# The last two expert steps joined to their tokens by TensorE, the other steps' rows gathered beside them

### What does this kernel compute?

```python
def hierarchical_moe(h, wg, bg, we, be, w_gate, w_up, w_down):
    ...                                   # router: a group of 4 experts, then its best 2
    combine = jnp.sum(jax.nn.one_hot(expert_idx, N_EXPERTS_2) * weights[..., None], axis=1)
    a = jnp.einsum("nd,edf->nef", hf, w_gate)
    b = jnp.einsum("nd,edf->nef", hf, w_up)
    u = jax.nn.silu(a) * b * combine[..., None]
    return jnp.einsum("nef,efd->nd", u, w_down)

    # second_block, at its end
    x = x + hierarchical_moe(rmsnorm_2(x, norm_moe_g[l]), ...)
    return rmsnorm_2(x, norm_final_g)
```

### What does the change do?

The rows of steps 10 and 11 (`LATE`) no longer go to memory. They stay in the two buffers `ybuf`, and PE multiplies them from the left by a matrix of 128 rows x 512 tokens that holds a token's weight where the row is the token's, and zero elsewhere. DVE forms these two matrices in step 0 with tokens on the partitions (`late_weights`), PE turns them in steps 3 and 4 (`turn_late`), DVE copies them out (`late_rows`). The products (`join`, 16 of them, two banks for each tile of tokens) add up over the two steps in PSUM and DVE adds them to the token rows (`add_late`).

The gathers wait only for the stores of steps 0 to 9, and for PE's last turn of input rows, since they now land where such rows lay (`y_in` in `x_flat` and `R6`). The rows of steps 10 and 11 in `y_rows`, which gathers still read, are zeroed near the start by four more fills of 256 KB. `out_tok` moves to another place.

```diff
+LATE = (NQUAD - 2, NQUAD - 1)
...
-        y_in = [ring[:, a, :].rearrange("p (t d) -> p t d", t=TT) for a in range(2)]
+        y_in = [a.rearrange("p (t d) -> p t d", t=TT) for a in (x_flat, R6[:, :])]
...
 # ACT
-                    act.wait_ge(sem("rows_blank"), 16 * NQUAD)
+                    act.wait_ge(sem("rows_blank"), 16 * (NQUAD + NSLOT))
...
             def y_out(q):
...
+                if q == 1:
+                    act.wait_ge(*reached("late_hits", 2))
                 for half in range(2):
                     ...
+                if q in LATE:
+                    return
...
             for t in range(TT):
-                act.wait_ge(*reached("out_sum", 2 * t + 2))
+                act.wait_ge(*reached("out_sum", 2 * TT + 2 * t + 2))
...
 # DVE
+            def late_weights(i):
+                step(nc.vector.tensor_scalar(late_pos, pos_in, -float(BLK * LATE[i]), None, ALU.add))
+                for a, rows in enumerate((late_hits[i], late_other)):
+                    step(nc.vector.tensor_tensor(rows.rearrange("p t (c r) -> p t c r", c=NSLOT), in_block, late_pos[:, a, :, :].unsqueeze(3).broadcast_to([P, TT, NSLOT, BLK]),
+                                                 ALU.is_equal))
+                    tt(rows, rows, wt2[:, a, :].unsqueeze(2).broadcast_to([P, TT, P]), ALU.mult)
+                nc.vector.tensor_tensor(late_hits[i], late_hits[i], late_other, ALU.add).then_inc(sem("late_hits"), 1)
...
                 hidden(q)
+                if q == 0:
+                    for i in range(2):
+                        late_weights(i)
+                if q in (3, 4):
+                    dve.wait_ge(*reached("late_mm", q - 2))
+                    nc.vector.tensor_copy(late_rows[q - 3], PS[4][:, :]).then_inc(sem("late_rows"), 1)
...
+            def add_late(t):
+                dve.wait_ge(*reached("out_sum", 2 * t + 2))
+                for half in range(2):
+                    dst = x_tok2[:, t, 512 * half:512 * (half + 1)]
+                    dve.wait_ge(*reached("join_mm", 2 * t + half + 1))
+                    nc.vector.tensor_tensor(dst, dst, PS[2 * t + half][:, :], ALU.add).then_inc(sem("out_sum"), 1)
...
             for t in range(TT):
                 add_experts(t)
+            for t in range(TT):
+                add_late(t)
                 if t:
                     scale_out(t - 1)
             scale_out(TT - 1)
...
 # POOL
+            for c in range(NSLOT):
+                nc.gpsimd.dma_start(late_part[c, BLK * LATE[0]:BLK * NQUAD, :], row_zeros[0:2 * BLK, :]).then_inc(sem("rows_blank"), 16)
...
             for a in range(2):
-                pool.wait_ge(sem(f"y_out{a}"), 16 * NSLOT * (NQUAD // 2))
+                pool.wait_ge(sem(f"y_out{a}"), 16 * NSLOT * (LATE[0] // 2))
+            pool.wait_ge(sem("q_turn_x"), 2 * NQUAD)
...
 # PE
+            def turn_late(i):
+                pe.wait_ge(*reached("late_hits", 2))
+                if i:
+                    pe.wait_ge(*reached("late_rows", i))
+                for t in range(TT):
+                    ins = nc.tensor.transpose(PS[4][:, 128 * t:128 * (t + 1)], late_hits[i][:, t, :], ident)
+                ins.then_inc(sem("late_mm"), 1)
+
+            def join(i, t):
+                for half in range(2):
+                    ins = nc.tensor.matmul(PS[2 * t + half][:, :], late_rows[i][:, 128 * t:128 * (t + 1)], ybuf[LATE[i] % 2][:, 512 * half:512 * (half + 1)],
+                                           start=(i == 0), stop=(i == 1))
+                    ...
...
                     turn_rows(q + 1)
+                if q in (3, 4):
+                    turn_late(q - 3)
                 if q:
                     down(q - 1)
             turn_hidden(NQUAD - 1)
+            pe.wait_ge(*reached("late_rows", 2))
+            pe.wait_ge(sem("q_xb"), 2 * NQUAD)
+            pe.wait_ge(sem("q_y"), 2 * (LATE[0] + 1))
+            join(0, 0)
             down(NQUAD - 1)
+            join(0, 1)
+            pe.wait_ge(sem("q_y"), 2 * NQUAD)
+            join(1, 0)
+            join(1, 1)
+            for t in (2, 3):
+                for i in range(2):
+                    join(i, t)
```

More of the change, by code:

```diff
@@ L96 @@
     ("k2c_mm", 1), ("pw_mm", 8), ("ab_mm", 8), ("w2o_mm", 4), ("xo_mm", 8), ("rl_mm", 1),
-    ("rank_mm", 1),
+    ("rank_mm", 1), ("late_mm", 2), ("join_mm", 8),
 ]
@@ L107 @@
 VECTOR_STAGES = [("gains1", 2), ("u_fold", 12), ("kw_ev", 16), ("gains2", 1), ("aff_v", 5), ("gain_both", 1), ("router_w", 1), ("glu_s", 2), ("a_s", 2), ("f_v", 5), ("c_v", 1),
-                 ("xtok_v", 8), ("x_ss", 1), ("x_inverse", 1), ("chosen", 1), ("token_slots", 2), ("first_hits", 3), ("block_tables", 1), ("out_sum", 8)]
+                 ("xtok_v", 8), ("x_ss", 1), ("x_inverse", 1), ("chosen", 1), ("token_slots", 2), ("first_hits", 3), ("block_tables", 1), ("late_hits", 2), ("late_rows", 2), ("out_sum", 16)]
 def bases(stages):
@@ L407, in build @@
         x_ss4, x_std4, x_rstd4 = (tokg[:, 48 + TT * i:48 + TT * (i + 1)] for i in range(3))
-        y_in = [ring[:, a, :].rearrange("p (t d) -> p t d", t=TT) for a in range(2)]
+        y_in = [a.rearrange("p (t d) -> p t d", t=TT) for a in (x_flat, R6[:, :])]
+        late_hits = [R7[:, 3072 + T * i:3072 + T * (i + 1)].rearrange("p (t s) -> p t s", t=TT) for i in range(2)]
+        late_other = SM[:, 2048:2048 + T].rearrange("p (t s) -> p t s", t=TT)
+        late_rows = [SM[:, 2048 + T * i:2048 + T * (i + 1)] for i in range(2)]
+        late_pos = R7[:, 2288:2288 + 2 * TT * NSLOT].rearrange("p (a t c) -> p a t c", a=2, c=NSLOT)
         last_sq = SM[:, 0:1024]
-        out_tok = R7[:, 0:4096].rearrange("p (t d) -> p t d", t=TT)
+        out_tok = R14[:, 0:4096].rearrange("p (t d) -> p t d", t=TT)
         out_ss = tokg[:, 16:16 + TT]
@@ L1917, in _ @@
                 nc.gpsimd.dma_start(x_rows[P * q:P * (q + 1), :], row_zeros).then_inc(sem("rows_blank"), 16)
-            pool.wait_ge(sem("rows_blank"), 16 * NQUAD)
+            late_part = y_rows.rearrange("(c q r) d -> c (q r) d", c=NSLOT, q=NQUAD)
+            for c in range(NSLOT):
+                nc.gpsimd.dma_start(late_part[c, BLK * LATE[0]:BLK * NQUAD, :], row_zeros[0:2 * BLK, :]).then_inc(sem("rows_blank"), 16)
+            pool.wait_ge(sem("rows_blank"), 16 * (NQUAD + NSLOT))
             for a in range(2):
@@ L2662, in down @@
                     ins.then_inc(sem("down_halves"), 1)
+            def turn_late(i):
[9 more added lines that the diff above has]
+                                           start=(i == 0), stop=(i == 1))
+                    if i == 1:
+                        ins.then_inc(sem("join_mm"), 1)
             for name, value in (("xtok_v", 2 * TT), ("x_sq", 2 * TT), ("thin_ev", 5), ("g_v", 2), ("token_slots", 2)):
```

### What did one profiled run look like?

The page is one execution under the profiler, slowest core; times in us unless marked ns, Lnnn a source line. Parts: engine busy times, 40 slices in busy tenths (PEclk is TensorE's granted clock), DMA queues, the critical chain, the costliest instruction groups (busy, mean ns, idle before and its releaser), DMA issues. The chain is left out here.

```text
span 1880.4 us, 20270 instructions
## 1 busy us (share of the span) xinstructions
PE 1717.4 (91%) x8099; PEld 879.7 (47%) x8099; DVE 617.8 (33%) x1164; ACT 398.4 (21%) x731; POOL 23.9 (1%) x34
## 2 busy tenths in 40 slices
PE   6998999999989999999999999999899998767882
PEld 4544455456846443444344334433458634433441
DVE  4604503554525011111110239835243413500113
ACT  5112113432112100101000030136511022300112
POOL 0100000000000000000000000000000000100001
PEclk9998999999999999999999999999999999888996
DMA  9711175111322999999999912211022131399955
GB/s 367 252 49 45 67 259 188 45 68 45 135 90 107 407 419 425 423 420 421 422 426 420 382 60 90 90 45 45 1 90 77 60 132 68 138 301 359 313 203 188
DMA packets 91824, 382.65 MB, mean 203 GB/s; under 512 B 10644, under 2 KB 10980, under 8 KB 76644
## 3 DMA queue, kind: packets, MB, share of 16 engines
q1 hardware_dynamic: 82084, 350.14, 48.0%
q10 hardware_dynamic: 5632, 16.78, 2.8%
q0 software_dynamic: 4032, 14.68, 2.0%
HBM read 466.51 MB, written 18.87 MB: 258 GB/s over the span
## 5 line engine op out<-in xcount | busy, mean ns | idle before, releaser
L1945 PE MATMUL bank<-H,weight_slots 128*128 128x512 f32 (+1 forms) x768 | 317.3, 572 | 4.7 <-ACT H L734 2.9
L1945 PEld LDWEIGHTS bank<-H,weight_slots 128*128 128x128 f32 x768 | 149.4, 196 | 165.9 <-issue 159.1
L1945 PE MATMUL bank<-R,weight_slots 128*128 128x512 f32 x448 | 194.9, 594 | 0.8 <-DVE R L1727 0.8
L2313 PE MATMUL bank<-weight_slots,SM 128*64 128x512 f32 x640 | 144.0, 595 | 9.4 <-DMA weight_slots<-in_w_up_e 9.4
L1945 PEld LDWEIGHTS bank<-R,weight_slots 128*128 128x128 f32 x448 | 84.5, 190 | 105.9 <-issue 104.1
L2647 PE MATMUL bank<-weight_slots,SM 128*32 128x256 f32 x1536 | 100.0, 419 | 36.3 <-DMA weight_slots<-in_expert_w_gate 23.0
L2341 PE MATMUL bank<-weight_slots,SM 128*64 128x512 f32 x384 | 114.9, 610 | 3.4 <-DMA weight_slots<-in_w_down_e 3.4
L1945 PE MATMUL bank<-R 128*128 128x128 f32 (+2 forms) x784 | 105.7, 290 | 9.7 <-DVE R L1842 6.2
L1945 PEld LDWEIGHTS bank<-R 128*128 128x128 f32 x784 | 96.8, 199 | 13.2 <-DVE R L1839 6.3
L2313 PEld LDWEIGHTS bank<-weight_slots,SM 128*64 128x64 f32 x640 | 45.5, 137 | 104.1 <-issue 84.0
L2647 PEld LDWEIGHTS bank<-weight_slots,SM 128*32 128x32 f32 x1536 | 54.2, 120 | 81.8 <-issue 43.3
(11 more groups left out here) (447 smaller groups left out, 1858.7 us busy)
## 6 DMA issues: line engine op xcount, KB each, us to landing
weight_slots<-in_expert_w_gate SPq DMA_DIRECT2D x51, 1024.0 KB
weight_slots<-in_expert_w_up SPq DMA_DIRECT2D x51, 1024.0 KB
R<-in_expert_w_down SPq DMA_DIRECT2D x51, 1024.0 KB
weight_slots<-in_w_up_e SPq DMA_DIRECT2D x24, 2048.0 KB, 17.5
weight_slots<-in_w_down_e SPq DMA_DIRECT2D x24, 2048.0 KB, 23.8
weight_slots<-in_w_in SPq DMA_DIRECT2D x18, 2048.0 KB, 10.1
weight_slots<-in_w_gate_e SPq DMA_DIRECT2D x16, 2048.0 KB, 17.0
weight_slots<-in_w_ada SPq DMA_DIRECT2D x12, 2048.0 KB, 10.7
```

The source lines that it names most:

```text
L1945: ins = nc.tensor.matmul(dst, lhsT, rhs, start=(i == 0), stop=(i == len(pairs) - 1))
L2313: ins = nc.tensor.matmul(b[64 * half:64 * half + 64, :], xs[:, 4 * rows + k, 64 * e:64 * e + 64], w[k][:, 512 * half:512 * half + 512], st ...
```

### How long did it take before?

| what | us |
|---|---|
| median of 3 runs (lowest, highest) | 1883.22 (1882.79, 1884.71) |
| the profiled execution's own time | 1882.18 |
| its span, first to last instruction | 1880.4 |
| PE busy, share of the span | 1717.4, 91% |
| DVE busy | 617.8, 33% |
| ACT busy | 398.4, 21% |
| POOL busy | 23.9, 1% |

### Faster or slower?

Faster: a run takes 0.5% less time than it did.

The changed kernel takes 1876.07 us (median of 5 runs, 1872.02 to 1876.38), the kernel before 1884.7 in the same comparison. The ratio is 0.995, with a 95% interval of 0.9936 to 0.9965. Two repeats gave 0.9949 (0.9929 to 0.997) and 0.9938 (0.9922 to 0.9955). The forecast was 1874.9, a gain of 8.3 us; the medians differ by 8.6 here, by 8.9 and 12.7 in the repeats. That the first agrees within 0.3 us is closer than such runs can tell.

The account below looks back on a forecast made before the run. The 31 us behind the last `down` hang on a trip through memory, then on DVE. Gathers 14.3 us earlier, less 6.0 paid back, gain 8.3: 1883.22 - 8.3 = 1874.9 us, range 1871.6 to 1879.5.

Parts of the forecast that it names:

- The start of the gathers: After step 9's stores, landing 5.2 us after issue, the first gather starts at 1839.65, 14.3 us earlier.
- The gathers and additions: Behind the first gather's start, gathers go as before and DVE's additions end 17.75 us later, at 1857.4.
- The rival with sooner landings: At the tail, gathers landing in 4.4 us give 1873.2; step 9's stores at 1.9 us, 1871.6; chance 0.17.
- the 3.2 us for a gather: Landing of a 512 KB gather by the Trainium skill's estimate; the time would be 2.8 us shorter than 1872.1.
- The end: DVE's late additions from PSUM, 1.37 us a tile, then scalings and last store: 14.7 us, paying back 6.0.
- The steps: Weights on DVE in step 0, turns in steps 3 and 4, fills: hidden, taken as nothing, upper end 2.5 us.
- The sign that I had named: In the steps ahead of the tail, the start of `down(10)` stays unmoved at 1838.75.
- The joins: Sixteen products on PE around the last `down`, 0.45 us each, covered by 6.8 us or more, costing nothing.
- rival 3: Gathers beside the steps share engines with loads and land in up to 18.5 us: slower, 1887.4; chance 0.05.

Follow-up runs that it names:

- e1: The changed kernel with the gathers also held until ScalarE's last copy of step 11; 1884.12 us, 1.0006 of the kernel before.
- e6: The changed kernel with the gathers also held until the copies of step 10; 1878.33 us, 0.997 of the kernel before.
- e2: The kernel before plus only the work put into the steps (late weights, turns, copies, fills), no joins; 1884.04 us against 1884.21.
- e4: The changed kernel with every join product issued twice, so the last two steps count double; 1885.54 us.
- v2: The changed kernel with step 10's down weights asked for only after step 9's stores, and one join moved earlier; 1879.25 us against 1875.2.
- e7: The changed kernel gathering from the input rows, so gathers need no step's stores (sums not the reference's); 1877.17 us.
- c1: The changed kernel run again, unaltered, beside other kernels; 1874.55 us against 1883.4 for the kernel before.
- c2: The changed kernel run again, unaltered, beside other kernels; 1875.2 us against 1887.88 for the kernel before.
- e8: The changed kernel with 64 long-met waits ahead of ScalarE's expert steps, moving its later instructions; one run, 1875.29 us.

### Why was the prediction right, point by point?

**The start of the gathers.** Foretold 11.8 us behind step 9's `down`, measured 11.5 to 11.7; the landing of 5.2 us taken from the earlier trace rows came out as 4.80. That this term sets the end is shown by e1 and e6, with a slope of one.

**The gathers and additions.** 17.75 us foretold from the earlier trace rows, 17.7 to 18.3 measured. The gathers ran as before although TensorE and ScalarE worked beside them: those whose landing the traces give took 5.7 to 6.5 us. The rival with sooner landings, and the 3.2 us for a gather, find no support.

**The end.** 14.7 us foretold, 14.1 measured: three pairs of late additions lie on this path, and behind each pair the next operation starts after 1.2 us (1866.88 to 1868.08 for the last), not 1.37. The 8 us that this part adds to the tail of before (14.1 in place of 6.1) are partly won back by 2 to 2.6 us of additions with no scalings between them; 14.5 us earlier, less 8.0, plus 2.3, is the tail's gain of 8.8.

**The steps.** Costed at nothing, and e2 agrees within 0.2%. In the changed kernel's timeline, which answers to the earlier trace rows, the cover is still there:

```profile
1670.85 0.69 DVE L1896 TENSOR_TENSOR R<-R,SM 128x512 f32<-128x512 f32 x1
...
1678.30 1.29 DVE L1879 TENSOR_TENSOR SM<-bank,small 128x512 f32<-128x512 f32 x2 [6.76 <-PE bank L2667]
...
1719.97 0.60 PE L2706 MATMUL bank<-const,R 128*128 128x128 f32 x4
...
1726.41 5.70 PE L2698 MATMUL bank<-R 128*32 128x512 f32 x32 [5.83 <-DMA R<-in_expert_w_down]
```

DVE still waits 6.76 us ahead of step 2's input, and TensorE still waits for weights behind the turns. The sign that I had named, step 10's `down` unmoved, was not met: it came 2.5 us later. That start scatters by 11 us over the profiles and e2's lies 0.65 us ahead of before, so the sign was badly chosen; the 2.5 us account for the span of 1874.3 in place of 1872.1.

**The joins: a term mis-sized, hidden all the same.** I took 0.45 us for a product, from 640 rows in 286.4 us. Two products show as four rows in 1.96 us, twelve as 24 in 10.57: a product is two rows, and costs 0.88 to 0.98. So the joins take twice what I said, and the cover of tile 3 was 1.7 us, where I had 9.5: the size took 5.2 us of it, and the late copies of ScalarE, which I had not foreseen, some 2.7. That the joins cost nothing all the same is partly luck. e4 shows what lies beyond the cover.

**Contention, rival 3.** It was given 0.05 by the traffic that follows step 9's stores, and there it does not decide. But contention is real: with the start 3 us earlier (v2) or 11 us earlier (e7) it cost more of the tail than the start won. The rival looked for it in the gathers' landing. In e7 that grew too, to 10.1 us, but no engine waited for it there; in v2 it stayed at 5.6 to 6.2. The loss lay in the engines that run beside the gathers, and in part in the clock of TensorE once it had been made to wait.

### What carries over to other kernels?

A trip through memory at the end is worth shortening by what its last wait is moved forward, less what the new path puts on the engine that ends the program; both can be read from rows of before. Where the steps' own products are counted to cost a new one, count products, not rows, and check the cover with the new size. And before moving a burst of transfers still further forward, look at which engines run beside it: in e7 and v2, where it met the steps, the time won at its start was lost in them. Where an engine seems to pause, take off the wait that it has in an undisturbed run first.

### What did the runs show of the hardware that was not expected?

While the gathers keep the transfer engines at a share of about 0.9 or more, ScalarE's copies come late: by 3.9 us in the changed kernel, 2.5 in c1, 3.8 in c2, 0.9 in e4 and 4.0 in v2. In e7 TensorE issues its instructions in fours, some four weight loads and four products in 1.4 us. In e1, where the gathers run behind the copies, ScalarE is not late (2.05 us, as before without gathers there); so it hangs on the gathers' traffic. In the changed kernel one small transfer of a queue for instructions lands between 1852.5 and 1853.0 us, 0.5 us ahead of the copy:

```profile
q14 instruction: 1, 0.01, 3.9%
```

One reading is that the engines' instructions, fetched by the same transfer engines, queue behind the gathers. The Trainium skill ("Runtime: NRT & Kernel Launch", section "Instruction fetch mechanics") says that an engine's instruction memory is refilled in blocks of 16 KiB by DMA while it runs, and that the cost of crossing a block is mostly hidden. Here, if it is that, it was not hidden. Whether it is the fetch stays open, and some rows speak against it: in e4 that small transfer lands between 1844.5 and 1844.6, behind the start of both copies (1842.57 and 1844.04); in e7 no transfer of either queue for instructions (q8, q14) lands between 1828.5 and 1845.25, while TensorE issues in fours. In e6 the copies ran beside the gathers with a delay of 0.6 us only, and e8 did not tell it apart.

TensorE's granted clock fell to 0.50 in three profiles, each time behind idle time of TensorE: in the gaps of e7, behind 4.28 us in v2, and behind 2.64 us ahead of the last `down` of e2. The kernel before had the same 2.64 us there and kept 1.00.
